# A two-layer hybrid decoder step on one core: the recurrent mixers' scans moved beside projections, gates by heads, norms as a pipeline

## What was changed

Layer 0. z is projected before v. The x transposes are emptied by DVE instead of ACT. The scan's tiles (csB, the states, the final state's transposes) leave the numbered list and become side tiles in banks 4 and 6 with semaphores `side_done` and `side_emptied`; their products are issued inside v's projection by `beside_v`. ACT copies v out of the banks first and applies the gelu after the scan; v's sum is a product inside u's projection (bank 7). The samples' decays move from POOL to ACT, eight copies of 128x128 with a per-partition scale for each sample (`decay_s0`). DVE's order of samples, centring and scaling changes: 0, 1, centre, 2, 3, scale, 4, masks, 5, and 6 and 7 after the mix. The bias of the mix is split in a high and a low part and added by two f32r products of one row by 256 columns for each head. out0 waits for each head of mixer A and each chunk of mixer B by itself; its squares are asked for at the eighth call.

Layer 1. The gates are computed in eight pieces of one head (Ln, scan, exponentials, products). The transposes of i and k, the attention inside chunks and the states' updates are side tiles in banks 4 to 7 inside g's projection (`beside_g`), with `side_copied` and `side_emptied`. The heads' outputs and norms are a pipeline: after head h's output PE makes head h-1's sum of squares, and DVE norms heads while PE goes on; the samples' updates come after all of them. The samples' states have six buffers instead of four; POOL only loads and stores, and ACT decays (`decay_h`).

A cut of the diff:

```diff
-            csb(0), csb(1)
-            for i in range(4):
-                ssd(i)
-                csb(i + 2)
-
-            for j in range(2):
+            def beside_v():
+                i = v_steps[0]
+                v_steps[0] += 1
+                if i in (1, 3, 5, 7):
+                    ssd(i // 2)
+                    csb(i // 2 + 2)
+                if i in (8, 9):
+                    states(i - 8)
+                if i == 10:
+                    pe.wait_ge(S("side_emptied"), STATES + 2)
+                    ssd(4)
+                    csb(6)
+                if i == 12:
+                    ssd(5)
+                    csb(7)
+                if i == 13:
+                    ssd(6)
+                if i == 15:
+                    ssd(7)
...
+            pe.wait_ge(empty["a"], emptied(n_of("cb"))[1])
+            csb(0), csb(1)
+            project("v", HT, DC, D, beside_v)
...
-                if i % 2 == 0 and i // 2 < 6:
-                    spread_bc(i // 2)
-                if i == 8:
+                if i in (0, 1, 4, 7, 11, 14):
+                    spread_bc((0, 1, 4, 7, 11, 14).index(i))
+                if i == 3:
                     pe.wait_ge(S("y_ssd_used"), 8)
+                    pe.wait_ge(S("v_gelu"), DC)
+                    for c in range(DC):
+                        last = mm(ps[:, 7, 0:T], ones, V[:, c, :], start=(c == 0), stop=(c == DC - 1))
+                    last.then_inc(S("mixer_sums"), 1)
+                if i == 9:
...
+                for part in (bs_hi, bs_lo):
+                    mm(split(b[:, 0:TP], 2), onehot_r[32:33, 0, :],
+                       part[:, h * P:(h + 1) * P].unsqueeze(1).broadcast_to([1, 2, P]), start=(part is bs_hi), stop=False)
                 for j in range(2):
-                    mm(b[:, j * P:(j + 1) * P], v_tm[:, j, h * P:(h + 1) * P], wsT[:, h, :], start=True, stop=False)
-                    last = mm(b[:, j * P:(j + 1) * P], ones[32:33, :], bsr[:, h * P:(h + 1) * P], start=False, stop=True)
...
+            def beside_g():
+                s = g_steps[0]
+                g_steps[0] += 1
+                if s in (2, 3, 5, 6):
+                    turn_i((2, 3, 5, 6).index(s))
+                if s in (8, 9):
+                    turn_samples(s - 8)
+                if s in (10, 11, 12, 13):
+                    turn_k(s - 10)
+                if s in (14, 16):
+                    attend((s - 14) // 2)
+                if s in (18, 19, 21, 22, 24, 25, 27, 28):
+                    update((18, 19, 21, 22, 24, 25, 27, 28).index(s))
...
+            def decay_s0(b_):
+
+                act.wait_ge(S(f"state_loaded{b_ % 4}"), 16 * (b_ // 4 + 1))
+                for c in range(DC):
+                    last = f(s0[b_ % 4][:, c, :], s0[b_ % 4][:, c, :], ACT.Copy, scale=exc[:, c, b_:b_ + 1])
+                last.then_inc(S("s0_decayed"), 1)
...
+            for h in range(9):
+                if h < 8:
+                    b = tile(n_of(f"ho{h}"))
+                    f(E[:, h, 0:TP], b[:, 0:TP], ACT.Copy).then_inc(empty["a"], 1)
+                    act.wait_ge(empty["a"], emptied(n_of(f"ho{h}"))[1])
+                    f(HT[:, h, 0:TP], E[:, h, 0:TP], ACT.Square).then_inc(S("ho_squares"), 1)
+                if h:
+                    b = tile(n_of(f"hn{h - 1}"))
+                    f(BC[:, h - 1, 0:TP], b[:, 0:TP], ACT.Sqrt, bias=eps_c, scale=1.0 / P).then_inc(empty["a"], 1)
+                if h in (4, 6):
+                    decay_h(h // 2 - 2)
+            for b_ in range(2, NB):
+                decay_h(b_)
```

More of the change, by code:

```diff
@@ L863, in _ @@
                 for half in range(2):
[L864 removed]
+                    b = take(n_of("xtm", 2 * j + half))
                     for c in range(4):
@@ L1191, in _ @@
-            for h in range(8):
-                b = take(n_of("ho", h))
+                if k < 2:
+                    sem, count = later_emptied(K_ROWS + 2 * half + 1)
+                    pe.wait_ge(sem, count)
+                b = take_later(UPD + k)
+                for c in range(4):
+                    hh = 4 * half + c
+                    last = mm(b[:, c * P:(c + 1) * P], kp_tm[r0:r0 + 64, j, hh * P:(hh + 1) * P],
+                              i_tm[r0:r0 + 64, j, hh * P:(hh + 1) * P], start=True, stop=True)
@@ L1193, in _, with head_squares @@
+            def head_squares(h):
+                b = take(n_of(f"hn{h}"))
+                pe.wait_ge(S("ho_squares"), h + 1)
+                mm(b[:, 0:TP], ones, HT[:, h, 0:TP], start=True, stop=True).then_inc(tile_done, 1)
+            project_split("g", D, between=beside_g)
+            for h in range(9):
+                if h == 8:
+                    head_squares(7)
+                    break
+                b = take(n_of(f"ho{h}"))
                 if h == 0:
-                    pe.wait_ge(empty["v"], emptied(n_of("upd", 7))[1])
+                    sem, count = later_emptied(UPD + 7)
+                    pe.wait_ge(sem, count)
@@ L1202, in _ @@
                 last.then_inc(tile_done, 1)
-            pe.wait_ge(empty["v"], emptied(n_of("isT", 1))[1])
-            for h in range(8):
-                b = take(n_of("hn", h))
-                pe.wait_ge(S("ho_squares"), h + 1)
-                mm(b[:, 0:TP], ones, HT[:, h, 0:TP], start=True, stop=True).then_inc(tile_done, 1)
+                if h:
+                    head_squares(h - 1)
             def hgrn_read(b_):
@@ L1461, in _ @@
             copies("cb", [CBT.rearrange("p k n -> p (k n)")])
-            act.wait_ge(S("conv_stored"), 32)
-            for c in range(DC):
-                b = tile(n_of("z", c))
-                f(Z[:, c, :], b[:, 0:T], ACT.Silu).then_inc(empty["a"], 1)
-            act.wait_ge(S("dec_in"), 1)
-            f(small[:, 160:224], small[:, 160:224], ACT.Exp).then_inc(S("dec_ready"), 1)
+            copies("ctl", [conv_o[:, i * 512:(i + 1) * 512] for i in range(3)], lambda b: b[0:11, :])
+            act.wait_ge(S("mixer_by_vector"), DECAY_EXPONENTS)
@@ new lines, in _ @@
+            for i in range(5):
+                lmat(i)
+            copies("v", [V[:, c, :] for c in range(4)], lambda b: b[:, 0:T])
+            for i in range(5, 8):
+                lmat(i)
+            act.wait_ge(S("mixer_by_vector"), SCALES_READY)
+            decay_s0(0), decay_s0(1)
+            for c in range(4, DC):
+                b = tile(n_of("v", c))
+                f(V[:, c, :], b[:, 0:T], ACT.Copy).then_inc(empty["a"], 1)
+            for half in range(2):
+                act.wait_ge(S("side_done"), TURNS + half + 1)
+                f(ssm_o[:, 4 * half:4 * half + 4, :].rearrange("p c n -> p (c n)"), side(TURNS + half), ACT.Copy) \
+                    .then_inc(S("side_emptied"), 1)
```

635 lines of the change are left out of this document (353 added, 282 removed).

## The computation

```python
# layer 0: mixer A (gated spatial mix) and mixer B (a chunked state-space scan)
u, v, z, xbc, dt = jnp.split(h @ w_in, SPLIT0, axis=-1)
u = jax.nn.gelu(u)
v = layernorm(jax.nn.gelu(v), a_ln_g, a_ln_b)
ya = chunk_spatial_gate(u, v, a_ws, a_bs)          # u * (tril(w) @ v + bias), 8 heads
xbc, conv_new = causal_dwconv(xbc, conv0, conv_w, conv_b)
xbc = jax.nn.silu(xbc)
dtf = jax.nn.softplus(dt + dt_bias)
y, ssm_new = ssd_scan(xs4, dtf, a, bm, cm, ssm0)   # 16 heads, chunks of 128
yb = group_rmsnorm((y + d_skip * xs4) * jax.nn.silu(z), b_norm, B_GROUPS)
out = jnp.concatenate([ya, yb], axis=-1) @ w_out

# layer 1: HGRN2, 8 heads with a 128x128 state each, chunks of 64
q, f, i, g = jnp.split(h @ w_in, 4, axis=-1)
fg = lb + (1.0 - lb) * jax.nn.sigmoid(f)
o, s_new = gla_chunked(silu(q), 1.0 - fg, i, log(fg), s0)
o = group_rmsnorm(o, c_norm, C_HEADS) * jax.nn.silu(g)
return o @ w_out
```

## Where the time went without the edit

| | us |
|---|---|
| three runs: median (lowest to highest) | 2239.31 (2233.41 to 2240.7) |
| the profiled execution | 2245.91 |
| its span, first to last instruction | 2244.2 |
| mean granted TensorE clock | 0.946 |
| layer 0's mixer, dt to the end of out0 | about 87 to 365 |
| layer 1's mixer, f to the end of out1 | about 779 to 1022 |
| expert loop and end | about 1237 to 2244 |

### Profiler output for the unedited kernel

The page is one execution under the profiler, slowest core; times in us unless marked ns, Lnnn a source line. Parts: engine busy times, 40 slices in busy tenths (PEclk is TensorE's granted clock), DMA queues, the critical chain, the costliest instruction groups (busy, mean ns, idle before and its releaser), DMA issues.

```text
span 2244.2 us, 27574 instructions
## 1 busy us (share of the span) xinstructions
PE 2058.1 (92%) x10563; PEld 1666.2 (74%) x10563; DVE 1434.9 (64%) x1638; ACT 1132.6 (50%) x1177; POOL 148.3 (7%) x179
## 2 busy tenths in 40 slices
PE   7887689989999998879889999999999999999995
PEld 6775576646999898646548788888888888888884
DVE  5417823343555654564335888888888888888884
ACT  4132122223444455103123877777777777777773
POOL 2001301010000000330010100000000000000000
PEclk9997789989999998679999999999999999999998
DMA  6331435464687353246553999999999999999992
GB/s 157 106 95 57 145 100 207 168 234 131 226 281 235 112 166 117 84 116 238 186 202 132 370 361 383 373 369 378 370 381 361 386 355 391 366 381 364 395 364 76
DMA packets 184174, 556.60 MB, mean 248 GB/s; under 512 B 12606, under 2 KB 15898, under 8 KB 183686
## 3 DMA queue, kind: packets, MB, share of 16 engines
q1 hardware_dynamic: 165326, 475.96, 58.7%
q0 software_dynamic: 17472, 74.82, 10.2%
q10 hardware_dynamic: 1296, 4.72, 0.5%
HBM read 533.76 MB, written 34.90 MB: 253 GB/s over the span
## 4 chain that ended last, share of the span: by engine, by line
PE 80%; DVE 12%; DMA 3%; ACT 3%; issue 2%; POOL 0%; POOLq 0%; DVEq 0%; ACTq 0%; SPq 0%
PE banks L1330 28%; PE banks L1321 14%; PE banks L740 7%; PE banks L772 6%; PE banks L773 5%; PE banks L774 5%; PE banks L792 4%; PE banks L1109 2%; DMA arena<-in_cache_mem_k 1%; PE banks L822 1%; PE banks L1342 1%; DVE arena L1953 1%; DMA arena<-in_xa_wq 1%; DVE arena L2023 1%; DVE arena L2164 1%
## 5 line engine op out<-in xcount | busy, mean ns | idle before, releaser
L2248 DVE TENSOR_TENSOR expert_parts<-arena,expert_parts 128x2048 fp32r<-128x2048 f32 x224 | 509.2, 2289 | 65.7 <-ACT expert_parts L1666 65.6
L1666 ACT ACTIVATE expert_parts<-arena 128x2048 fp32r<-128x2048 f32 x224 | 428.6, 1917 | 110.0 <-PE banks L1330 89.3
L1330 PE MATMUL banks<-expert_parts,token_parts 128*128 128x512 f32 x1920 | 459.5, 397 | 3.6 <-DVE token_parts L2251 3.6
L1330 PEld LDWEIGHTS banks<-expert_parts,token_parts 128*128 128x128 f32 x1920 | 360.1, 188 | 90.7 <-issue 3.8
L772 PE MATMUL banks<-token_parts,weight_parts 128*128 128x264 f32 x960 | 281.3, 293 | 31.6 <-DVE weight_parts L1723 11.2
L2248 DVE TENSOR_TENSOR weight_parts<-arena,weight_parts 128x2048 fp32r<-128x2048 f32 x112 | 255.8, 2290 | 60.0 <-ACT weight_parts L1666 60.0
L773 PE MATMUL banks<-token_parts,weight_parts 128*128 128x264 f32 x960 | 278.6, 290 | 0.0
L774 PE MATMUL banks<-token_parts,weight_parts 128*128 128x264 f32 x960 | 278.3, 290 | 0.0
L1723 DVE TENSOR_TENSOR weight_parts<-arena,weight_parts 128x1024 fp32r<-128x1024 f32 (+1 forms) x146 | 171.6, 1193 | 139.9 <-ACT weight_parts L1370 126.4
L1666 ACT ACTIVATE weight_parts<-arena 128x2048 fp32r<-128x2048 f32 x112 | 215.0, 1921 | 60.7 <-PE banks L1321 37.8
L1370 ACT ACTIVATE weight_parts<-arena 128x1024 fp32r<-128x1024 f32 (+1 forms) x146 | 150.1, 1035 | 186.0 <-PE banks L774 156.9
(11 more groups left out here) (429 smaller groups left out, 2306.5 us busy)
## 6 DMA issues: line engine op xcount, KB each, us to landing
arena<-in_moe_w_gate SPq DMA_DIRECT2D x112, 1024.0 KB, 7.7
arena<-in_moe_w_up SPq DMA_DIRECT2D x112, 1024.0 KB, 7.3
arena<-in_moe_w_down SPq DMA_DIRECT2D x112, 1024.0 KB, 7.3
arena<-in_ev_w_in SPq DMA_DIRECT2D x36, 512.0 KB, 3.7
arena<-in_cache_mem_k POOLq DMA_DIRECT2D x16, 1024.0 KB, 6.7
arena<-in_cache_mem_v POOLq DMA_DIRECT2D x16, 1024.0 KB, 6.0
arena<-in_od_w_in SPq DMA_DIRECT2D x32, 512.0 KB, 3.8
token_rows<-in_x_prompt POOLq DMA_DIRECT2D x25, 512.0 KB, 5.3
```

The source lines that it names most:

```text
L1330: last = mm(ps[:, 2 * (kind == "up") + half, :], x, w[:, k * width + half * SL:k * width + (half + 1) * SL], start=(c == 0 and w is hi and ...
L1666: f(parts_of(u)[0], raw_of(u), ACT.Copy).then_inc(S("hi_made"), 1)
L2248: TT(lo, raw_of(u), hi.bitcast(F32), ALU.subtract).then_inc(S("lo_made"), 1)
```

## A guess before measuring

Expert loop PE-bound and untouched; in the changed stretches, PE partly at low clock and chains of waits on DVE and ACT. Gains 27 + 22 + 0 + 17 + 22 = 88 us, less 7: 81; 2239.3 - 81 = 2158 us, range 2137 to 2186.

## On the chip

Run time went down by 4.0%.

| kernel | median us (lowest to highest) | against the kernel before |
|---|---|---|
| before, beside it | 2239.9 (2233.41 to 2240.7) | |
| changed | 2149.74 (2147.24 to 2153.05) | 0.9604, 95% interval 0.9582 to 0.9627 |

The account below looks back on a forecast made before the run.

Parts of the forecast that it names:

- The five parts: Stretches of layers 0 and 1 that the change touches: gains of 27 + 22 + 0 + 17 + 22 = 88 us.
- The 7 us taken off: Deduction from the summed 88 us for waits at 36 side tiles, 0.2 us each.
- rival B: Side tiles serialise: projections wait for DVE, v 69 us instead of 51, 33 us less gain, 2191; chance 0.22.
- Part 1: Layer 0, dt product to scan's end, scan inside v's projection: 93 us against 120, 27 us gained.
- Part 2: Layer 0, u projection and mix, sample decays on ACT: 62 us against 84.2, 22 us gained.
- about half of 11.63 us: Layer 0's mix: share of 16 one-row fp32 products to be replaced by f32r ones, 9 us instead of 12.2.
- Part 3: out0: first eight chunks start as heads arrive, nothing late, reciprocal and scaling still exposed: zero gain.
- my bound of -1: out0: lower bound around the zero forecast, whose upper bound was +5 (slower).
- Part 4: Layer 1 up to the states, gates by heads, two PE gaps gone: 17 us gained, bounds 8 and 19.
- the 1.5 us that I had charged: Layer 1's gates by heads: allowance for new waits from more small instructions.
- Part 5: Layer 1, heads and samples: 58.5 us against 80.3, 22 us gained, bounds 12 and 30.
- Rival C: Clock falls to 1.2 GHz in v, u and g: 125 us more, slower than before at 2283; chance 0.03.

Follow-up runs that it names:

- v_serial: Changed kernel with the scan's side tiles behind v's projection instead of inside it (two first decay tiles stay ahead); 2166.34 us.
- pool_decay: Changed kernel with layer 0's sample decays done by POOL again, one multiplication per sample, not by ACT; 2150.52 us.
- busy_mix: mix_order's kernel plus 12 unread 128x128 products in PE's three gaps ahead of layer 0's mix; 2144.98 us.
- mix_full_rows: mix_order's kernel with the mix's one-row bias products replaced by 128-row products of other data, so the bias is left out; 2135.68 us (one run).
- norms_between: Changed kernel with each head's norm on DVE behind a sample's update instead of all norms ahead of the updates; 2156.54 us.
- bias_fp32: Changed kernel with the mix's bias added as before the change, by one-row fp32 products of 128 columns per head and half; 2157.15 us.
- mix_order: Changed kernel with ACT copying avT out of its banks before the last sample's decay; 2143.38 us.
- busy_both: Changed kernel plus unread 128x128 products: 20 before out0's ninth chunk, 26 before layer 1's first state read; 2150.58 us.
- mix_full_bias: mix_order's kernel, complete, with the bias divided by 128 in all 128 rows and added by two 128-row f32r products; 2140.57 us.
- best_full: mix_full_bias plus 20 unread products before out0's ninth chunk and 26 before layer 1's first state read; 2139.45 us.
- g_serial: Changed kernel with layer 1's attention tiles and eight state updates behind g's projection, the first 14 steps still inside; 2158.45 us.

## Afterwards

### Why the forecast held, point by point

The five parts together gained 91.6 us for the 88 forecast, with errors of +5.7, -1.8, +1.0, -3.4 and +2.1 us that partly cancel: that the sum is so close is in part luck. The 7 us taken off and the 4.1 us in work that was not touched make up the rest of the 14.7 us between the spans' 95.7 and the forecast's 81. One slip of the sums has no effect on the outcome: 2186 takes in rival B up to five sixths (28 of its 33 us), not two thirds.

**Part 1, right in kind, 5.7 us too small.** v with the scan took 51.2 us for 51 forecast, with PE at 48.55 of it. The stretch before it was mis-sized: 36.1 us for 42. z ended 27.7 us after the start for 30, as dt and z's first twelve records (six products) lie ahead of it, and the transposes and sums took 8.4 us for 12: with ACT's Silu hidden under z they had no wait left. v_serial shows 13 us of the stage to be overlap, so rival B (69 us for v) was far off: DVE's chain fits.

**Part 2, 1.8 us too large, from two errors that nearly cancel.** u up to the mix took 48.5 us. The terms of the chain add to 50.5 without the 1 us of waits that they were said to hold, so 51.5 with it. Smaller than taken were the squares and half the gelus (3.1 us for 4.5) and root with reciprocal (2.4 for 3.8); the sample's decay was 2.45 us for 2.3, its state 5.22 us as taken. The mix took 15.5 us for 10.5, in which PE's wait for avT's bank was 2.16 us for 1.5 and the products 13.3 for 9. The step that failed is the reading of rows 1: the 12.2 us at half clock held only the last four of eight heads, 2.9 us each. The first four had run earlier, from 267.78, the first three of them at full clock:

```profile
267.78 0.49 PE L1008 MATMUL banks<-arena 128*128 128x128 f32 x2
...
278.98 0.80 PE L1008 MATMUL banks<-arena 128*128 128x128 f32 x2 [3.25 <-DVE arena L1988]
```

So "about half of 11.63 us" was the fp32 work of four heads at half clock, not of eight. The sum named no clock of its own; 9 us for eight heads could only have come about at full clock (1.07 us a head), and the one-row products, which the change made cheaper but did not take away, kept six of eight heads at half.

**Part 3, right.** The ninth chunk waits 5.05 us for DVE's scaling (5.12 before); 1.0 us was gained, at the edge of my bound of -1.

**Part 4, 3.4 us too large.** Both gaps are gone, but three waits for low parts (0.23, 0.67, 1.14 us) and one of 1.64 us for ACT took their place, more than the 1.5 us that I had charged. And g, from 798.6 by the distance of its products, took 43.3 us for 39. The side tiles, twenty in g, took 15.3 us by the distance of the starts, near the 14.7 taken. But going from the split products to the fp32 ones and back costs something too:

```profile
836.52 1.16 PE L1257 MATMUL banks<-arena 64*128 64x128 f32 x8
837.61 0.39 PE L794 MATMUL banks<-token_parts,weight_parts 128*128 128x264 f32 x1
837.84 0.28 PE L795 MATMUL banks<-token_parts,weight_parts 128*128 128x264 f32 x1
...
838.32 0.28 PE L796 MATMUL banks<-token_parts,weight_parts 128*128 128x264 f32 x1
838.53 1.16 PE L1257 MATMUL banks<-arena 64*128 64x128 f32 x8
```

The first product behind a side tile holds PE for 0.20 to 0.23 us and the last ahead of one for 0.21, where 0.12 is usual. The latter holds only for the ten tiles with 64 rows or columns, as those shown; ahead of the ten of 128 rows and columns it stays at 0.12 to 0.13. Over the twenty tiles this makes 2.9 us. With the 1.64 us wait, 23.4 for g itself and 15.3 for the tiles that is g's 43.3. Moving the second half of the side tiles behind g costs 1.0 to 2.5 us; that most of this part's gain lies in the gates by heads follows from the diff, but no run tests it.

The second profile of the changed kernel shows what the first does not. Behind the same wait of 1.64 us for ACT the granted clock fell inside g, to 0.53 between 823.18 and 825.80, and came back by itself. The same tile in the second and in the first profile:

```profile
821.71 0.36 PE L794 MATMUL banks<-token_parts,weight_parts 128*128 128x264 f32 x1 [1.64 <-ACT arena L1719]
...
822.87 1.98 PE L1243 MATMUL banks<-arena 128*64 128x64 f32 x32
```

```profile
819.53 1.15 PE L1243 MATMUL banks<-arena 128*64 128x64 f32 x32
```

It cost 1.4 us (118.7 instead of 117.3 from f to the end of g). The ten other profiles in which g is as in the changed kernel divide in the same way: in v_serial, pool_decay, busy_mix and mix_full_rows the stage took 118.7 us and the clock fell behind this wait, in norms_between, bias_fp32, mix_order, busy_both, mix_full_bias and best_full it took 117.2 to 117.3.

**Part 5, 2.1 us too small.** Heads 26.2 us for 26, updates and reads 25.6 for 28, tail 4.5 for 4.3. The reads' clock was released after two samples. On DVE the first norm starts at 846.93 and the eight follow each other without a gap, 2.65 us apart:

```profile
846.93 1.75 DVE L2366 RECIPROCAL arena<-arena 128x256 f32<-128x256 f32 x1 [6.08 <-ACT arena L1774]
...
849.58 1.75 DVE L2366 RECIPROCAL arena<-arena 128x256 f32<-128x256 f32 x1
```

**The 7 us taken off for waits at side tiles** were there in part, and not as waits: 2.9 us in g as the changes between kinds of products; in v, where both kinds are fp32, the waits at the scan's tiles sum to 1.0 us beside 1.7 us for a copy of v. The granted clock was 1.00 in both in the first profile. Rival C, drawn from a rule on short idles between groups of products, did not happen in v or u, whose granted clock was 0.99 or more in every profile in which they run as changed. In g it happened in small, 1.4 us behind one wait in five of twelve profiles, so the remark that PE's idle in pieces under 2 us speaks against it was too strong. The clock fell in the mix as well, and there it did so without any idle (mix_order).

### What to carry to other kernels

Issue the small products of a serial chain between the tiles of a projection: they cost PE their own time and 0.1 to 0.2 us where the kind of product changes, and between the large products the clock stayed at 1.00 but for one fall behind a wait of 1.64 us. A busy PE is no guarantee of its clock: look for products with a contraction of one row in stretches with a low granted clock, and try them with full rows. Read an edit's effect from the stage that it touches; here the work behind out1, which no edit touched, varied by up to 8 us between executions, more than most of these edits were worth. And compare with more than one profile of the kernel itself: two of the changed kernel differed by 1.4 us in a stage where g_serial was to show its effect.

### What was not expected of the hardware

- With half of the products at a contraction of one row the granted clock fell to 0.5 within three heads although PE was busy for 12.94 of 12.94 us; the same number of products at 128 rows kept 1.00.
- The fp32 products behind such a pair took 0.64 us at full clock instead of 0.36.
- Behind one wait of 1.64 us between products at full clock, the granted clock fell to half in one profile of the changed kernel and stayed at 1.00 in the other.
- Products with a stationary operand of 8 columns (the state reads) kept the clock at full for seven samples in a row (mix_order), with a spread of 40 rows by 512 columns ahead of most.
- With 26 unread products (7.7 us) in PE's wait for the norms the state reads came to full clock one sample earlier in busy_both, and the first read started no later (28.4 us behind the first head in both kernels). mix_order's reads did the same without them, so this is not shown to be their work.
- Going from split products to fp32 ones and back cost PE about 0.1 us for a tile of 128 rows and columns and 0.2 for one of 64 rows or columns, 2.9 us in g.
